# Attention inside an encoder layer: part of the softmax row sums moved from VectorE to TensorE column tiles, and the key and value generation put in another order

## The chip, the cores and the metric

The kernel runs on the 8 cores of one Trainium2 chip. Each core has TensorE (matrix products into PSUM), VectorE, ScalarE, GpSimd (POOL) and DMA queues, which follow their own instruction streams in order and wait for each other through semaphores. The metric is the device time in microseconds of the slowest core; lower is better.

## The reference

One encoder layer, on x of 2 x 8192 x 1024. What matters here is the attention branch: 8 heads, query and key of 192 elements (128 plus 64 rotary), value of 128, keys and values expanded from a compressed row of 256.

```
kv = (rms_norm(c_kv, kv_norm_g) @ w_ukv).reshape(B, S, N_HEADS, QK_NOPE + V_DIM)
k_nope, v = kv[..., :QK_NOPE], kv[..., QK_NOPE:]
...
def attend(q_blk):
    s = jnp.einsum('bqhd,bkhd->bhqk', q_blk, k).astype(jnp.float32) * scale
    p = jax.nn.softmax(s, axis=-1).astype(v.dtype)
    return jnp.einsum('bhqk,bkhd->bqhd', p, v)
```

Ahead of it stand the projections of the input, and behind it a gated mixer, an output projection and a gated MLP with a convolution of width 3.

## The kernel before, in words

Each core holds 2048 queries of one sequence and all its 8192 keys. The change touches only the attention stage. That stage is one loop over 1024 **blocks** n = 64 b + kt. A **sweep** b (0 to 15) is one head (b // 2) and one half of the queries (1024 of them), and goes over 64 key tiles kt of 128 keys. A block is a 128x1024 score tile, keys on the partitions.

Per block: `scores` (L676) makes six matmuls on half of the array's rows each, into two PSUM banks; ScalarE's exponential (in `act_prog`, recorded at L959) writes the bf16 tile Pb[n % 6]; `values_1` (L696) and `values_2` (L710 on) make four half-array matmuls into banks 4 and 5. VectorE sums the probabilities: `add_pair` (L1418) adds the two tiles of a pair of blocks, 128x2048, into the f32 `accS`. At a sweep's end `fold` (L1430) makes 128x1024 of it, `take_b` (L1436) and ScalarE's `take_a` free banks 4 and 5, and six blocks later `sums` (L752) has TensorE add over the partitions with an f32 matrix of ones. ScalarE's `inverse` and VectorE's `normalise` (twelve blocks into the sweep) finish it.

Keys and values of the next head are **generated** on the way, in 16 groups of 512 keys a head: `make_1`, `make_2` on TensorE, `k_out` on ScalarE, which evacuates the key part, and `v_out` (L1413) on VectorE, which evacuates the value part. Counted from a sweep's start, `gen_step` puts them at blocks 8, 14, 22, 28, 36, 42, 50, 56 of an odd sweep and at 0, 6, 14, 20, 28, 34, 42, 48 of an even one; for the first head they come every four blocks.

Scores, generations and sums share three pairs of PSUM banks. They take turns in the order of the list USER, and `slot_free` (L663) lets TensorE write a pair only when its user three turns back has been read: by the exponential (`p_exp`), by both `k_out` and `v_out` (`k_ev`, `w_ev`), or by the logarithm in `inverse` (`p_ln`). The exponential of block n waits for the readers of block n-6: TensorE's values and VectorE's add (`p_acc`). The order on every engine is that of its loop in the text. TensorE goes in steps of two blocks: `make_1`, sums, scores n+3, values_1 of n-2 and n-1, `make_2`, scores n+4, values_2 of n-2 and n-1.

Of the kernel before, what the change touches and what calls it, by code (L numbers as in the profile page):

```python
# [8 lines left out]
BF16 = mybir.dt.bfloat16  # L9
# [3 lines left out]
ALU = mybir.AluOpType  # L13
# [7 lines left out]
H = 8  # L21
# [70 lines left out]
def build():  # L92
# [38 lines left out]
    def sem(name):  # L131
        return es.enter_context(nc.semaphore(name))
# [68 lines left out]
    vq = [mem.alloc(512, F32, "q") for _ in range(2)]  # L201
    mem.free("q", "late")

    KT = mem.alloc(S, BF16, "B")
    VV = mem.alloc(S, BF16, "B")
    NP = 6
# [77 lines left out]
    a_sqp, a_sqa, a_sqd, a_ss, a_lr, a_r, a_E, a_xn = [sem("a_" + n) for n in ("sqp", "sqa", "sqd", "ss", "lr", "r", "E", "xn")]  # L284
    a_prj, a_sqc, a_ssc, a_ls, a_s, a_kvn = [sem("a_" + n) for n in ("prj", "sqc", "ssc", "ls", "s", "kvn")]
    a_t, a_u, a_rt, a_sqr, a_krs, a_krc = [sem("a_" + n) for n in ("t", "u", "rt", "sqr", "krs", "krc")]
    a_tk, a_skn, a_red, a_nrm, a_rk = [sem("a_" + n) for n in ("tk", "skn", "red", "nrm", "rk")]
    b_q, b_sqq, b_cq, b_ssq, b_E = [sem("b_" + n) for n in ("q", "sqq", "cq", "ssq", "E")]
    q_mm, q_sq, q_ss, q_u, q_ln, q_rs, q_add, q_fin, q_rot = [sem("q_" + n) for n in ("mm", "sq", "ss", "u", "ln", "rs", "add", "fin", "rot")]

    d_halo = sem("d_halo")
    k_mm, k_ev, w_mm, w_ev = [sem(n) for n in ("k_mm", "k_ev", "w_mm", "w_ev")]
    d_qx, d_kx = sem("d_qx"), [sem("d_kx%d" % i) for i in range(2)]
    p_oca, p_fold = sem("p_oca"), sem("p_fold")
    p_s, p_exp, p_pv, p_acc, p_sa, p_v1a, p_v1b, p_v2a = [sem("p_" + n) for n in ("s", "exp", "pv", "acc", "sa", "v1a", "v1b", "v2a")]
    k_h1, w_h1 = sem("k_h1"), sem("w_h1")
    p_oc, p_sum, p_ln, p_inv, p_o = [sem("p_" + n) for n in ("oc", "sum", "ln", "inv", "o")]
# [30 lines left out]

    GEN_AT = {gen_step(h, g): (h, g) for h in range(H) for g in range(16) if h > 0 or g > 3}
    SUM_AT = {64 * b + 70: b for b in range(2 * H - 1)}  # L330
    TURN, USER = {}, []
    for _g in range(4):
        TURN[("g", _g)] = len(USER)
# [3 lines left out]
        USER.append(("s", _n))  # L337
    for _n in range(0, N_ALL, 2):
        _new = []
        if _n in GEN_AT:  # L340
            _new.append(("g", 16 * GEN_AT[_n][0] + GEN_AT[_n][1]))
        if _n in SUM_AT:
            _new.append(("b", SUM_AT[_n]))
        for _x in (_n + 3, _n + 4):
            if _x < N_ALL:
                _new.append(("s", _x))
        for _u in _new:
            TURN[_u] = len(USER)
            USER.append(_u)
# [130 lines left out]
    def pe_prog(e):  # L480
# [182 lines left out]
        def slot_free(kind, i):  # L663

            u = TURN[(kind, i)]
            if u >= 3:
                was, j = USER[u - 3]
                if was == "s":
                    e.wait_ge(p_exp, j + 1)
                elif was == "g":  # L670
                    e.wait_ge(k_ev, j + 1)
                    e.wait_ge(w_ev, j + 1)
                else:
                    e.wait_ge(p_ln, j + 1)

        def scores(n):  # L676
            b, kt = divmod(n, 64)
            h, qb = divmod(b, 2)
            q0 = qb * 1024
            qa, qc, qx = slice(q0, q0 + 512), slice(q0 + 512, q0 + 1024), slice(qb * 512, (qb + 1) * 512)  # L680
            ks = slice(kt * 128, (kt + 1) * 128)
            ba, bb = ring("s", n)
            sa, sb = PB[ba], PB[bb]
            slot_free("s", n)
            if qb == 0 and kt % 4 == 0:
                i = 16 * h + kt // 4
# [49 lines left out]
        def make_2(h, g):  # L736
            gs = slice(g * 512, (g + 1) * 512)
            bk, bv = ring("g", 16 * h + g)
            e.wait_ge(k_h1, 16 * h + g + 1)
            e.wait_ge(w_h1, 16 * h + g + 1)  # L740
            inst = None
            for c in range(2):
                for j in (0, 1) if c == 0 else (2, 3):
                    kk = slice(g * 512 + j * 128, g * 512 + (j + 1) * 128)
                    for cc in range(2):
                        inst = e.matmul(PB[bv][:, j * 128:(j + 1) * 128], lhsT=kvnT[LO, cc, kk], rhs=wkv[LO, cc, 1024 + h * 128:1152 + h * 128], start=False, stop=(cc == 1), skip_group_check=True)
                if c == 1:
                    inst.then_inc(w_mm, 1)
                inst = e.matmul(PB[bk], lhsT=wkv[HI, c, h * 128:(h + 1) * 128], rhs=kvnT[HI, c, gs], start=False, stop=(c == 1), skip_group_check=True)  # L749
            inst.then_inc(k_mm, 1)  # L750

        def sums(b, ba, bb):  # L752
            e.wait_ge(p_fold, b + 1)
            e.matmul(PB[ba], lhsT=onesf, rhs=accF[:, 0:512], start=True, stop=True)
            e.matmul(PB[bb], lhsT=onesf, rhs=accF[:, 512:1024], start=True, stop=True).then_inc(p_sum, 1)

        for g in range(4):
            make_1(0, g)
            make_2(0, g)
        e.wait_ge(d_qx, 256)  # L760
        for n in range(3):
            scores(n)
        for n in range(0, N_ALL, 2):
            if n in GEN_AT:
                make_1(*GEN_AT[n])
            if n in SUM_AT:
                slot_free("b", SUM_AT[n])
                sums(SUM_AT[n], *ring("b", SUM_AT[n]))
            if n + 3 < N_ALL:
                scores(n + 3)  # L770
            if n > 0:
                values_1(n - 2)
                values_1(n - 1)
            if n in GEN_AT:
                make_2(*GEN_AT[n])
            if n + 4 < N_ALL:
                scores(n + 4)
            if n > 0:
                values_2(n - 2)
                values_2(n - 1)  # L780
# [176 lines left out]
    def act_prog(e):  # L957
        def act(out, in_, func, **kw):
            return e.activation(out=out, in_=in_, func=func, **kw)  # L959
# [101 lines left out]
        q_eps(4)  # L1061
        phase_end(e, PH_KEYS)
        e.wait_ge(a_nrm, 1)
        act(rstdk, rstdk, AF.Ln, scale=1.0 / 192.0, bias=epsc).then_inc(a_rk, 1)
        e.wait_ge(a_rk, 1)
        act(rstdk, rstdk, AF.Exp, scale=-0.5, bias=lnsc)

        def q_squares(i):
# [28 lines left out]
        def k_out(h, g):  # L1097
            i = 16 * h + g
            e.wait_ge(k_mm, i + 1)
            act(KT[:, g * 512:(g + 1) * 512], PB[ring("g", i)[0]], AF.Identity).then_inc(k_ev, 1)  # L1100
# [17 lines left out]
        for n in range(N_ALL):  # L1118
            b, kt = divmod(n, 64)
            h = b // 2  # L1120
            ba, bb = ring("s", n)
            e.wait_ge(p_sa, n + 1)
            e.wait_ge(p_s, n + 1)
            if n >= NP:
                e.wait_ge(p_pv, n - NP + 1)
                e.wait_ge(p_v2a, n - NP + 1)
                e.wait_ge(p_acc, (n - NP) // 2 + 1)
            act(Pb[n % NP], psum[:, ba * 512:(ba + 2) * 512], AF.Exp, scale=rstdk[:, kt * 8 + h:kt * 8 + h + 1]).then_inc(p_exp, 1)
            if n - 2 in GEN_AT:
                k_out(*GEN_AT[n - 2])  # L1130
            if b > 0 and kt == 2:
                take_a(b - 1)
            if n - 3 in SUM_AT:
                inverse(SUM_AT[n - 3], ring("b", SUM_AT[n - 3])[0])
# [75 lines left out]
    def dve_prog(e):  # L1210
# [178 lines left out]

        e.wait_ge(e_qa, 1)  # L1390
        e.memset(qrh[64:128, :], 0.0)
        e.tensor_copy(out=qabs, in_=PB[0][:, 0:32]).then_inc(e_qab, 1)
        for i in range(2):
            e.wait_ge(e_s, i + 1)
# [23 lines left out]
        def add_pair(n):  # L1418
            b, kt = divmod(n, 64)
            i = n % NP  # L1420
            e.wait_ge(p_exp, n + 2)
            if kt == 0:
                if b > 0:
                    e.wait_ge(p_fold, b)
                e.tensor_copy(out=accS, in_=Pall[:, i * 1024:(i + 2) * 1024]).then_inc(p_acc, 1)
            else:
                e.wait_ge(p_acc, n // 2)
                tt(accS, Pall[:, i * 1024:(i + 2) * 1024], accS, ALU.add).then_inc(p_acc, 1)

        def fold(b):  # L1430
            e.wait_ge(p_acc, 32 * (b + 1))
            if b > 0:
                e.wait_ge(p_sum, b)
            tt(accF, accS[:, 0:1024], accS[:, 1024:2048], ALU.add).then_inc(p_fold, 1)
# [15 lines left out]
            v_out(0, g)  # L1450
        for n in range(0, N_ALL, 2):
            b, kt = divmod(n, 64)
            if n in GEN_AT:
                v_out(*GEN_AT[n])
            if kt == 0 and b > 0:
                fold(b - 1)
                take_b(b - 1)
            add_pair(n)
            if n - 6 in SUM_AT:
                normalise(SUM_AT[n - 6])  # L1460
        fold(2 * H - 1)
# [446 lines left out]
```

## Time and profile before

| what | value |
|---|---|
| three runs | 2857.48, 2862.2, 2975.96 us, median 2862.2 |
| profiled execution | 2863.1 us |
| its span, slowest core (core 2) | 2861.6 us (all cores 2841.6 to 2861.6) |
| busy: TensorE, VectorE, ScalarE, POOL | 88%, 71%, 58%, 17% |
| mean granted clock of TensorE | 0.964 |
| attention, first to last exponential of core 2 | 475.9 to 1834.1 us |

The busy shares are averages over stages. In the 40 slices of the page attention is the long stretch in which TensorE and VectorE show nines and ScalarE eights. The records of matmuls have modelled ends and overlap, so TensorE's pace is read from the starts of its matmuls, not from its busy time.

### The profile page before, as it was taken

What the parts mean: (1) busy time and instruction counts of PE and PEld (TensorE: products, weight loads), DVE (VectorE), ACT (ScalarE), POOL (GpSimd) and SP (SyncE); (2) the same over time, 40 slices, a digit from 0 to 9 for tenths busy, and PEclk for the clock granted to TensorE, in tenths of its full rate; (3) what the DMA queues carried; (4) which work ended last, traced back from release to release, by engine and by line L of the source; (5) the groups of instructions that cost most, each with busy time, mean ns of one, the idle gap of its engine ahead of it and who ended that gap; (6) DMA issues with size and microseconds to landing.
All of it is one profiled execution on the core that took longest, in us unless ns stands there. A gap on an engine that the chain in (4) does not pass through costs nothing.

```text
span 2861.6 us, 58710 instructions; the slowest of 8 cores (2841.6 to 2861.6 us)
## 1 busy us (share of the span) xinstructions
PE 2525.0 (88%) x19562; PEld 1249.5 (44%) x19562; DVE 2023.9 (71%) x1789; ACT 1650.3 (58%) x1815; POOL 484.5 (17%) x431
## 2 busy tenths in 40 slices
PE   3876777999999999999999999798599989989989
PEld 1332235555454554545455454344244434444434
DVE  3766685999999999999999999745111157734871
ACT  2753573888888888888888888632011124412430
POOL 3632170000000000000000000024222223421440
PEclk9998897999999999999999999899799999999999
DMA  8853102000000000000000003110733234574645
GB/s 137 128 131 126 41 1 52 18 16 16 11 16 11 17 15 13 17 11 15 13 17 17 11 15 68 29 50 1 103 30 30 44 82 55 72 113 86 74 65 120
DMA packets 152138, 134.75 MB, mean 47 GB/s; under 512 B 42672, under 2 KB 131888, under 8 KB 151600
## 3 DMA queue, kind: packets, MB, share of 16 engines
q0 software_dynamic: 100480, 66.89, 18.3%
q1 hardware_dynamic: 51376, 64.11, 7.8%
q8 instruction: 176, 2.88, 0.4%
q14 instruction: 106, 0.87, 0.1%
HBM read 159.57 MB, written 13.11 MB: 60 GB/s over the span
## 4 chain that ended last, share of the span: by engine, by line
PE 44%; DVE 36%; issue 10%; DMA 5%; ACT 4%; POOL 1%; DVEq 1%; SPq 0%; ACTq 0%; POOLq 0%
DVE big L1222 27%; PE psum L319 25%; DVE big L1213 5%; PE psum L949 5%; ACT big L959 4%; DMA big<-wup 2%; PE psum L689 2%; PE psum L709 2%; PE psum L693 2%; PE psum L691 2%; PE psum L718 2%; DVE big L1306 1%; DMA big<-wC 1%; DVE big L1416 1%; DMA big<-posp 1%
## 5 line engine op out<-in xcount | busy, mean ns | idle before, releaser
L959 ACT ACTIVATE big<-psum,big 128x1024 bf16<-128x1024 f32 (+3 forms) x1143 | 1197.5, 1113 | 353.6 <-PE psum L319 281.9
L319 PE MATMUL psum<-big 128*128 128x512 bf16 (+3 forms) x5510 | 1049.1, 346 | 222.8 <-ACT big L959 47.9
L1222 DVE TENSOR_TENSOR big<-big 128x2048 f32<-128x2048 bf16 (+4 forms) x558 | 1195.6, 2145 | 65.7 <-ACT big L959 13.3
L319 PEld LDWEIGHTS psum<-big 128*128 128x128 bf16 x5510 | 464.5, 99 | 795.1 <-issue 316.6
L959 ACT ACTIVATE big<-psum 128x1024 bf16<-128x1024 f32 (+7 forms) x461 | 318.3, 713 | 587.6 <-PE psum L319 428.0
L689 PE MATMUL psum<-big 64*128 64x512 bf16 x1024 | 386.4, 377 | 38.9 <-DVE big L1416 25.6
L1222 DVE TENSOR_TENSOR big<-psum,big 128x512 f32<-128x512 f32 (+2 forms) x170 | 96.2, 600 | 416.0 <-ACT big L959 228.3
L690 PE MATMUL psum<-big 64*128 64x512 bf16 x1024 | 389.6, 380 | 0.0
L692 PE MATMUL psum<-big 64*128 64x512 bf16 x1024 | 386.4, 377 | 0.0
L694 PE MATMUL psum<-big 64*128 64x512 bf16 x1024 | 386.3, 377 | 0.0
L693 PE MATMUL psum<-big 64*128 64x512 bf16 x1024 | 385.8, 377 | 0.0
L691 PE MATMUL psum<-big 64*128 64x512 bf16 x1024 | 385.7, 377 | 0.0
L1213 DVE SCALAR_TENSOR_TENSOR big<-psum,big 128x1023 f32<-128x1023 f32 (+5 forms) x435 | 355.4, 842 | 34.9 <-ACT big L959 11.8
L1639 POOL TENSOR_TENSOR big<-big 128x512 bf16<-128x512 f32 (+7 forms) x227 | 257.5, 1151 | 545.3 <-DVE big L1222 246.6
L709 PE MATMUL psum<-big 64*128 64x512 bf16 x1024 | 304.9, 378 | 25.9 <-DVE big L1440 25.3
L718 PE MATMUL psum<-big 64*128 64x512 bf16 x1024 | 305.2, 378 | 0.7 <-PE psum L710 0.7
L710 PE MATMUL psum<-big 64*128 64x512 bf16 x1024 | 305.3, 378 | 0.0
L719 PE MATMUL psum<-big 64*128 64x512 bf16 x1024 | 305.3, 378 | 0.0
L1645 POOL DMA_DIRECT2D big<-wC x8 | 4.2, 562 | 1309.0 <-PE psum L749 1309.0
L959 ACT ACTIVATE big<-big 128x512 f32<-128x512 f32 (+6 forms) x182 | 146.0, 819 | 92.9 <-DVE big L1222 53.6
L689 PEld LDWEIGHTS psum<-big 64*128 64x128 bf16 x1024 | 96.1, 94 | 201.6 <-issue 147.6
L709 PEld LDWEIGHTS psum<-big 64*128 64x128 bf16 x1024 | 95.8, 94 | 133.5 <-issue 37.1
(97 smaller groups left out, 2262.2 us busy)
## 6 DMA issues: line engine op xcount, KB each, us to landing
big<-wup POOLq DMA_DIRECT2D x44, 512.0 KB, 6.3
big<-big SPq DMA_DIRECT2D x320, 64.0 KB, 2.0
big<-xkv POOLq DMA_DIRECT2D x12, 1024.0 KB, 18.7
big<-wdn POOLq DMA_DIRECT2D x16, 704.0 KB, 8.8
big<-xkv SPq DMA_DIRECT2D x4, 2048.0 KB, 9.5
big<-xq SPq DMA_DIRECT2D x4, 2048.0 KB, 17.9
out<-big SPq DMA_DIRECT2D x16, 512.0 KB, 8.0
xn_keep<-big SPq DMA_DIRECT2D x4, 1024.0 KB, 10.1
```

The lines of the kernel that those rows point to most:

```text
L319: inst = e.matmul(out, lhsT=l, rhs=rh, start=(i == 0), stop=(i == len(pairs) - 1))
L689: e.matmul(sa, lhsT=RT[LO, ks], rhs=QR[LO, h, qx], start=True, stop=False, skip_group_check=True)
L690: e.matmul(sb, lhsT=RT[HI, ks], rhs=QR[HI, h, qx], start=True, stop=False, skip_group_check=True)
L691: e.matmul(sa, lhsT=KT[LO, ks], rhs=QN[LO, h, qa], start=False, stop=False, skip_group_check=True)
L692: e.matmul(sb, lhsT=KT[HI, ks], rhs=QN[HI, h, qc], start=False, stop=False, skip_group_check=True)
L693: e.matmul(sa, lhsT=KX[LO, ks], rhs=QX[LO, h, qx], start=False, stop=True, skip_group_check=True).then_inc(p_sa, 1)
L694: e.matmul(sb, lhsT=KX[HI, ks], rhs=QX[HI, h, qx], start=False, stop=True, skip_group_check=True).then_inc(p_s, 1)
L709: e.matmul(PB[4], lhsT=VV[LO, ks], rhs=Pb[n % NP][LO, 0:512], start=first, stop=False, skip_group_check=True).then_inc(p_v1a, 1)
L718: e.matmul(PB[5], lhsT=VV[LO, ks], rhs=Pb[n % NP][LO, 512:1024], start=False, stop=end, skip_group_check=True).then_inc(p_v2a, 1)
L959: return e.activation(out=out, in_=in_, func=func, **kw)
L1213: return e.scalar_tensor_tensor(out=out, in0=in0, scalar=scalar, in1=in1, op0=op0, op1=op1)
L1222: return e.tensor_tensor(out=out, in0=in0, in1=in1, op=op)
```

## The change

In each sweep, four groups of four blocks (those that begin at blocks 8, 22, 40 and 56) are no longer added by `add_pair`. Instead, at the start of the step four blocks later, TensorE multiplies each of the four tiles by a bf16 matrix of 32 columns whose first column is ones, in 128x32 column tiles: four matmuls of 512 columns into the first bank of a pair and four into the second, each on its own 32 partitions. VectorE's `add_columns` adds these two banks into the first half of `accS`, ahead of the step's `add_pair`. The group takes a turn in the ring of PSUM pairs ("c"), and the exponential of a block six later waits for the column matmuls (`p_col`) in place of the add.

The order of a generation moves too: `make_2` from behind `values_1` to ahead of it, `k_out` from behind exponential n+2 to behind exponential n+3, and `v_out` from ahead of `add_pair(n)` (and of fold and take) to behind it.

```diff
+    COL = [64 * _b + _i for _b in range(2 * H) for _i in (8, 22, 40, 56)]
+    COL_AT = {_m + 4: _m for _m in COL}
+    COL_NO = {_m + _i: _c for _c, _m in enumerate(COL) for _i in range(4)}
...
     for _n in range(0, N_ALL, 2):
         _new = []
+        if _n in COL_AT:
+            _new.append(("c", COL_AT[_n]))
...
+                elif was == "c":
+                    e.wait_ge(p_acc, ACC_NO[("c", j)] + 1)
...
+        def columns(m):
+            ba, bb = ring("c", m)
+            slot_free("c", m)
+            e.wait_ge(p_exp, m + 4)
+            for i in range(4):
+                qs = slice(32 * i, 32 * i + 32)
+                p = Pb[(m + i) % NP]
+                e.matmul(PB[ba][qs, :], lhsT=ones32, rhs=p[:, 0:512], start=True, stop=True)
+            for i in range(4):
+                qs = slice(32 * i, 32 * i + 32)
+                p = Pb[(m + i) % NP]
+                inst = e.matmul(PB[bb][qs, :], lhsT=ones32, rhs=p[:, 512:1024], start=True, stop=True)
+                inst.then_inc(p_col, 1)
...
         for n in range(0, N_ALL, 2):
+            if n in COL_AT:
+                columns(COL_AT[n])
             if n in GEN_AT:
                 make_1(*GEN_AT[n])
...
             if n + 3 < N_ALL:
                 scores(n + 3)
+            if n in GEN_AT:
+                make_2(*GEN_AT[n])
             if n > 0:
                 values_1(n - 2)
                 values_1(n - 1)
-            if n in GEN_AT:
-                make_2(*GEN_AT[n])
...
-                e.wait_ge(p_acc, (n - NP) // 2 + 1)
+                if n - NP in COL_NO:
+                    e.wait_ge(p_col, 4 * COL_NO[n - NP] + 4)
+                else:
+                    e.wait_ge(p_acc, ACC_NO[(n - NP) // 2 * 2] + 1)
...
-            if n - 2 in GEN_AT:
-                k_out(*GEN_AT[n - 2])
+            if n - 3 in GEN_AT:
+                k_out(*GEN_AT[n - 3])
...
+        def add_columns(m):
+            ba, bb = ring("c", m)
+            e.wait_ge(p_col, 4 * COL_NO[m] + 4)
+            e.wait_ge(p_acc, ACC_NO[("c", m)])
+            tt(accS[:, 0:1024], psum[:, ba * 512:(ba + 2) * 512], accS[:, 0:1024], ALU.add).then_inc(p_acc, 1)
...
-            if n in GEN_AT:
-                v_out(*GEN_AT[n])
             if kt == 0 and b > 0:
                 fold(b - 1)
                 take_b(b - 1)
-            add_pair(n)
+            if n in COL_AT:
+                add_columns(COL_AT[n])
+            if n not in COL_NO:
+                add_pair(n)
+            if n in GEN_AT:
+                v_out(*GEN_AT[n])
```

VectorE before, from the end of sweep 13 into sweep 14. L1416 is `v_out`, L1222 on 128x2048 the pair adds, L1222 on 128x1024 first the fold and then the normalisation, L1440 `take_b`, L1425 the copy that begins a sweep.

```order
L1416 CAST big<-psum 128x512 [waits w_mm]
L1222 TENSOR_TENSOR big<-big 128x1024 [waits p_acc,p_sum]
L1440 COPY big<-psum 128x512 [waits p_v2a,p_o]
L1425 CAST big<-big 128x2048 [waits p_exp,p_fold]
L1222 TENSOR_TENSOR big<-big 128x2048 [waits p_exp,p_acc] x2
L1416 CAST big<-psum 128x512 [waits w_mm]
L1222 TENSOR_TENSOR big<-big 128x2048 [waits p_exp,p_acc] x4
L1222 TENSOR_TENSOR big<-big 128x1024 [waits p_inv,p_oca,p_oc]
L1416 CAST big<-psum 128x512 [waits w_mm]
```

VectorE now, at the same place. L1454 is `v_out`, L1258 the adds (that from PSUM is `add_columns`), L1484 `take_b`, L1463 the copy.

```order
L1258 TENSOR_TENSOR big<-big 128x1024 [waits p_acc,p_sum]
L1484 COPY big<-psum 128x512 [waits p_v2a,p_o]
L1463 CAST big<-big 128x2048 [waits p_exp,p_fold]
L1454 CAST big<-psum 128x512 [waits w_mm]
L1258 TENSOR_TENSOR big<-big 128x2048 [waits p_exp,p_acc] x3
L1454 CAST big<-psum 128x512 [waits w_mm]
L1258 TENSOR_TENSOR big<-psum,big 128x1024 [waits p_col,p_acc]
L1258 TENSOR_TENSOR big<-big 128x2048 [waits p_exp,p_acc]
L1258 TENSOR_TENSOR big<-big 128x1024 [waits p_inv,p_oca,p_oc]
L1258 TENSOR_TENSOR big<-big 128x2048 [waits p_exp,p_acc]
L1454 CAST big<-psum 128x512 [waits w_mm]
```

The `v_out` of step 0 stood ahead of the fold and stands behind the copy. That of step 14 stood ahead of pair add 14 and now stands behind the column add, pair add 12, the normalisation and pair add 14; pair adds 8 and 10 are gone.

TensorE now, at steps 26 and 28 of sweep 14. L781 and L785 are the column matmuls, L706 to L711 the scores, L726 and L735 begin `values_1` and `values_2`, L744 and L750 are `make_1`, L763 and L766 `make_2`.

```order
L781 MATMUL psum<-big 32x512 [waits p_exp]
L781 MATMUL psum<-big 32x512 x3
L785 MATMUL psum<-big 32x512 x4
L706 MATMUL psum<-big 128x512 [waits p_exp]
...
L726 MATMUL psum<-big 128x512 [waits p_exp,w_ev,p_v2a,p_pv]
...
L744 MATMUL psum<-big 128x512 [waits p_acc]
L750 MATMUL psum<-big 128x128 x4
...
L763 MATMUL psum<-big 128x128 [waits k_h1,w_h1]
...
L706 MATMUL psum<-big 128x512 [waits p_exp,k_ev,d_kx0]
```

The column matmuls come first in their step, `make_1` of step 28 takes the pair of banks that the column add has read, and `make_2` now follows one set of scores after `make_1`, ahead of the values.

## Rows read from the trace of the kernel before

**Rows 1.** Windows cut at sweep starts: us, busy (x instructions) by engine, PEclk, DMA.
```profile
647.00:732.00 85.00, 81.42 (x820) 43.84 (x818) 79.74 (x44) 73.60 (x77) 0.00 (x0) 1.00 0.06 14
...
903.00:988.00 85.00, 79.45 (x800) 42.63 (x796) 79.39 (x44) 73.50 (x76) 0.00 (x0) 1.00 0.06 14
...
1584.00:1671.00 87.00, 81.55 (x803) 43.26 (x800) 79.63 (x44) 73.96 (x76) 0.00 (x0) 0.98 0.06 14
```
**Rows 2.** Groups, 647 to 1671 us: count | busy us, mean ns | idle before <-releasers.
```profile
L1222 DVE TENSOR_TENSOR big<-big 128x2048 f32<-128x2048 bf16 x372 | 851.8, 2290 | 32.9 <-ACT big L959 4.4
...
L1222 DVE TENSOR_TENSOR big<-big 128x1024 f32<-128x1024 f32 x12 | 14.6, 1220 | 1.0 <-DVE big L1222 1.0
```
**Rows 3.** Timeline of VectorE, 1395 to 1401: start, us, what, [idle before <-releaser].
```profile
1392.95 7.08 DVE L1222 TENSOR_TENSOR big<-big 128x2048 f32<-128x2048 bf16 x3
1399.95 0.69 DVE L1416 CAST big<-psum 128x512 bf16<-128x512 f32 x1
1400.55 2.28 DVE L1222 TENSOR_TENSOR big<-big 128x2048 f32<-128x2048 bf16 x1
```
**Rows 4.** Timeline of TensorE, 1308.4 to 1311.2, blocks without a generation.
```profile
1308.90 0.38 PE L689 MATMUL psum<-big 64*128 64x512 bf16 x1
1308.92 0.38 PE L690 MATMUL psum<-big 64*128 64x512 bf16 x1
...
1309.98 0.38 PE L689 MATMUL psum<-big 64*128 64x512 bf16 x1
...
1311.06 0.38 PE L689 MATMUL psum<-big 64*128 64x512 bf16 x1
```
**Rows 5.** Timeline of TensorE, 1304.3 to 1308.3, a step with a generation.
```profile
1304.55 0.38 PE L727 MATMUL psum<-big 64*128 64x512 bf16 x1
...
1307.38 0.38 PE L719 MATMUL psum<-big 64*128 64x512 bf16 x1
```
**Rows 6.** Timeline of ScalarE, 1303.2 to 1309.5: `k_out`, then exponentials.
```profile
1306.79 0.60 ACT L959 ACTIVATE big<-psum 128x512 bf16<-128x512 f32 x1 [0.90 <-PE psum L749]
1307.29 3.12 ACT L959 ACTIVATE big<-psum,big 128x1024 bf16<-128x1024 f32 x3
```
**Rows 7.** Timeline of VectorE, 1417 to 1445, the start of odd sweep 11.
```profile
1432.97 0.69 DVE L1416 CAST big<-psum 128x512 bf16<-128x512 f32 x1 [3.05 <-PE psum L746]
1433.57 8.21 DVE L1222 TENSOR_TENSOR big<-big 128x2048 f32<-128x2048 bf16 x4
1441.70 0.68 DVE L1416 CAST big<-psum 128x512 bf16<-128x512 f32 x1
```
**Rows 8.** Timeline of VectorE, 1498 to 1521, the start of even sweep 12.
```profile
1515.04 0.69 DVE L1416 CAST big<-psum 128x512 bf16<-128x512 f32 x1 [2.26 <-PE psum L746]
```
**Rows 9.** Timeline of TensorE, 90 to 93 us, full-array matmuls ahead of attention.
```profile
89.70 3.62 PE L319 MATMUL psum<-big 128*128 128x512 bf16 x16
```
**Rows 10.** Timeline of TensorE, 1424.6 to 1428.2, into and out of the row sums.
```profile
1425.21 0.38 PE L719 MATMUL psum<-big 64*128 64x512 bf16 x1
1425.52 1.12 PE L754 MATMUL psum<-big 128*128 128x512 f32 x2
...
1427.44 0.39 PE L689 MATMUL psum<-big 64*128 64x512 bf16 x1
```
**Rows 11.** Timeline of TensorE, 1417 to 1445, its waits at the start of sweep 11.
```profile
1421.74 0.37 PE L709 MATMUL psum<-big 64*128 64x512 bf16 x1 [2.37 <-DVE big L1440]
...
1430.75 0.37 PE L727 MATMUL psum<-big 64*128 64x512 bf16 x1 [0.98 <-ACT big L959]
...
1442.53 0.37 PE L689 MATMUL psum<-big 64*128 64x512 bf16 x1 [1.00 <-DVE big L1416]
```
**Rows 12.** Windows after the wait between sweeps, sweeps 1 and 5; the last three columns again clock, DMA.
```profile
566.00:570.00 4.00, 2.75 (x14) 1.32 (x16) 3.90 (x4) 1.80 (x2) 0.00 (x0) 0.66 0.00 0
...
907.00:911.00 4.00, 1.63 (x16) 0.83 (x14) 3.72 (x5) 3.28 (x4) 0.00 (x0) 1.00 0.01 2
```
**Rows 13.** Waits, 647 to 1671 us: in total, times, longest us.
```profile
PE psum L689 <- DVE big L1416: 21.9, 48, 1.0
```

More of the change, by code:

```diff
@@ L202, in build @@
     mem.free("q", "late")
+    ones32 = mem.alloc(32, BF16, "B")
     KT = mem.alloc(S, BF16, "B")
@@ L286, in build @@
     a_t, a_u, a_rt, a_sqr, a_krs, a_krc = [sem("a_" + n) for n in ("t", "u", "rt", "sqr", "krs", "krc")]
-    a_tk, a_skn, a_red, a_nrm, a_rk = [sem("a_" + n) for n in ("tk", "skn", "red", "nrm", "rk")]
+    a_tk, a_skn, a_red, a_nrm = [sem("a_" + n) for n in ("tk", "skn", "red", "nrm")]
     b_q, b_sqq, b_cq, b_ssq, b_E = [sem("b_" + n) for n in ("q", "sqq", "cq", "ssq", "E")]
@@ L293, in build @@
     d_qx, d_kx = sem("d_qx"), [sem("d_kx%d" % i) for i in range(2)]
-    p_oca, p_fold = sem("p_oca"), sem("p_fold")
+    p_oca, p_fold, p_col = sem("p_oca"), sem("p_fold"), sem("p_col")
     p_s, p_exp, p_pv, p_acc, p_sa, p_v1a, p_v1b, p_v2a = [sem("p_" + n) for n in ("s", "exp", "pv", "acc", "sa", "v1a", "v1b", "v2a")]
@@ L330, in build @@
     SUM_AT = {64 * b + 70: b for b in range(2 * H - 1)}
+    COL = [64 * _b + _i for _b in range(2 * H) for _i in (8, 22, 40, 56)]
+    COL_AT = {_m + 4: _m for _m in COL}
+    COL_NO = {_m + _i: _c for _c, _m in enumerate(COL) for _i in range(4)}
+    ACC_NO, FOLD_AT = {}, []
+    for _n in range(0, N_ALL, 2):
+        if _n % 64 == 0 and _n > 0:
+            FOLD_AT.append(len(ACC_NO))
+        if _n in COL_AT:
+            ACC_NO[("c", COL_AT[_n])] = len(ACC_NO)
+        if _n not in COL_NO:
+            ACC_NO[_n] = len(ACC_NO)
+    FOLD_AT.append(len(ACC_NO))
     TURN, USER = {}, []
@@ L339, in build @@
         _new = []
+        if _n in COL_AT:
+            _new.append(("c", COL_AT[_n]))
         if _n in GEN_AT:
@@ L1063, in act_prog @@
         e.wait_ge(a_nrm, 1)
-        act(rstdk, rstdk, AF.Ln, scale=1.0 / 192.0, bias=epsc).then_inc(a_rk, 1)
-        e.wait_ge(a_rk, 1)
+        act(rstdk, rstdk, AF.Ln, scale=1.0 / 192.0, bias=epsc).then_inc(a_nrm, 1)
+        e.wait_ge(a_nrm, 2)
         act(rstdk, rstdk, AF.Exp, scale=-0.5, bias=lnsc)
@@ L1391, in dve_prog @@
         e.memset(qrh[64:128, :], 0.0)
+        e.memset(ones32[:, 1:32], 0.0)
+        e.memset(ones32[:, 0:1], 1.0)
         e.tensor_copy(out=qabs, in_=PB[0][:, 0:32]).then_inc(e_qab, 1)
@@ L1426, in add_pair @@
             else:
-                e.wait_ge(p_acc, n // 2)
+                e.wait_ge(p_acc, ACC_NO[n])
                 tt(accS, Pall[:, i * 1024:(i + 2) * 1024], accS, ALU.add).then_inc(p_acc, 1)
+        def add_columns(m):
[3 more added lines that the diff above has]
+            tt(accS[:, 0:1024], psum[:, ba * 512:(ba + 2) * 512], accS[:, 0:1024], ALU.add).then_inc(p_acc, 1)
         def fold(b):
-            e.wait_ge(p_acc, 32 * (b + 1))
+            e.wait_ge(p_acc, FOLD_AT[b])
             if b > 0:
```

## The prediction

> **What bounds the kernel now.** The windows cut at the first exponential of each sweep [rows 1] come first: twelve sweeps from 647 to 1671 us take 1024 us, so a head (an even and an odd sweep of 64 blocks, counted from 0) takes 170.7 us, and VectorE is busy for some 93% of it. The groups of instructions [rows 2] say with what: one 128x2048 add for each pair of blocks, 2.29 us. VectorE's timeline [rows 3] gives the pitch: three adds take 7.08 us, so one starts (7.08 - 2.29) / 2 = 2.395 us after the other, and an evacuation of V (`v_out`) between two adds costs only 0.4 us more: 2.21 from the third add to the evacuation, 0.60 from there to the next, in place of 2.395.
>
> TensorE's timeline [rows 4] gives its own pitch: scores start at 1308.90, 1309.98 and 1311.06, so a pair of blocks takes 2.16 us. A pair of blocks with a generation [rows 5] runs from 1304.55 to 0.22 after the last start at 1307.38: 3.05 us, 0.87 for `make_1` and `make_2`. Exponentials can start every 1.0 us [rows 6]. So per sweep: VectorE 31 adds x 2.395 + 8 x 0.4 + the copy 1.3 + fold, take and normalise 3.1 = 81.9 us, and it is idle 3.05 us at the row sums of an odd sweep [rows 7] and 2.26 at those of an even one [rows 8]. That gives 84 to 85, which is the sweep; an odd one at a lower clock takes 86. TensorE: 64 x 1.08 + 8 x 0.87 + sums 2.0 = 78. VectorE bounds, but only by 4 us a sweep. Gain is limited by that from the start.
>
> **What is removed.** Eight of 32 pair adds a sweep, 8 x 2.395 = 19.2 us, against four adds of 128x1024 out of PSUM; the nearest row is the f32 add of that size, 1.22 us [rows 2], 1.33 with the 0.10 between dependent adds. VectorE falls to 81.9 - 19.2 + 5.3 = 68.0 us a sweep.
>
> **What is added on TensorE.** Eight 32-column matmuls a group, 64 groups in all. No row shows column tiles. Lower bound: four run side by side as two half-array ones do (starts 0.02 us apart [rows 4], a pair each 0.216), 2 x 0.216 = 0.43 us. Upper bound: one after another, 8 x 0.216 = 1.73 us, the pitch of sixteen full-array matmuls in 3.62 us [rows 9]. The change of tile shape adds to both: into the row sums 1425.21 to 1425.52 is 0.31 in place of 0.216 (0.09), and about as much out [rows 10]. I take 0.62, since adjacent tiles do overlap in this kernel.
> The Trainium skill, TensorEngine Tiling (Array Packing), section Key Properties, says that changing the tiling mode drains the array. By that rule each change would cost the rest of a matmul, 0.38 - 0.216 = 0.16, so 0.75 a group and 64 x 0.13 = 8 us more; the row with 0.09 stands against a full drain, and I keep 0.62.
>
> The group delays a second thing. Exponential n+2 writes over a block that the column matmuls read, so it starts when they end, T + 0.88 (T is TensorE's start of step n), and ends at T + 2.0; scores n+4 take its PSUM slot and start at T + 2.1 where TensorE would reach them at T + 1.7. So a column step takes 3.16 us in place of 2.16: 1.0 a group.
>
> **What is moved.** `v_out` now stands behind `add_pair(n)`, and TensorE's scores n+5 take the slot of the generation and wait for it. Without lag of VectorE, add n starts at T, `v_out` ends at T + 2.21 + 0.69 = T + 2.9, and scores n+5 start 0.14 later, just when TensorE gets there (T + 3.05). Any lag of VectorE is therefore paid in full by TensorE. And the column add makes a lag: it is first on VectorE, waits for the column matmuls until T + 0.88, runs 1.33, and add n starts at T + 2.2 where its exponentials were ready at T. VectorE idled for the removed pairs just before, so their time is not used but spent waiting. The next generation comes one or two steps later:
> - step 12 has columns, the add, the normalisation (1.2) and step 14 a second add and a `v_out`: add 14 starts at 12's T + 5.6, which is 2.4 after step 14's T. TensorE waits 2.4, in each sweep. The row for this [rows 7, 11]: the normalisation ahead of `v_out` at 1441.70 already makes the scores at 1442.53 wait 1.00.
> - step 26 columns, 28 generation: add 28 at 26's T + 4.6, lag 1.4, in each sweep.
> - step 44 columns, then generation at 48 (even sweep): lag 1.6, at 50 (odd): 1.9.
> - the generations at 20, 34 (even) and 36 (odd), three adds after the last wait: 0.3, 0.3, 0.5. Sum 2 x 2.4 + 2 x 1.4 + 1.6 + 1.9 + 1.1 = 12.2 us a head.
> - at the seven others `k_out`, now behind exponential n+3, ends at about T + 3.15: 0.2 each, 1.4 a head. That ScalarE no longer idles 0.90 ahead of `k_out` [rows 6] is worth nothing while it is no bound.
>
> Between sweeps, into an odd one: fold and take follow the last add without the old lag, TensorE waits 1.0 in place of 2.37 [rows 11]. Into an even one `v_out` of step 0 stands behind fold, take and copy: 2.8. Together 3.8 a head. Around the sums the wait of `make_1` for the logarithm, 0.98, stays in the odd sweep, 0.7 more behind it, and 1.2 in the even one: 2.9.
>
> **The sum**, one head, on TensorE: 128 x 1.08 = 138.2; 16 generations x 0.87 = 13.9; sums 2 x 2.0 = 4.0; column groups 8 x 1.0 = 8.0; waits 12.2 + 1.4 + 3.8 + 2.9 = 20.3. Total 184.4, against 170.7: +13.7 us, seven heads +96. Of the remaining two sweeps, the first (twelve generations four blocks apart) loses some 4, the last (none) gains some 2: +2. The profiled execution took 2863.1 us (median of the runs 2862.2, so they agree): 2863 + 98 = **2961 us**. Nothing outside attention changes. The granted clock falls to 1.2 GHz for a moment after the 2.4 us wait between sweeps [rows 12], in most heads and not in all [rows 1]; 86 against 85 us. Waits of that size become three a head in place of one, so 0 to +16 us more; I take 0 and keep the 16 for the range.
>
> **Rivals.**
> 1. Column tiles run one after another: +1.3 us on each of 64 steps, +83: 3044 us. For it: all four read all 128 rows, and each needs its own weights. The Trainium skill, TensorE: Matmul & The Clock Gate, section The mechanism, says a weight load overlaps matmuls in flight only when the row group differs. Against: full-array matmuls with a load each keep 0.216 [rows 9], so loads are hidden here on common rows. Chance 0.15.
> 2. The lag does not reach TensorE: column matmuls are sent early enough, the stalls of 12.2 a head shrink to under 3, and the waits between sweeps to 2. Then a head is 164.1 + 1.4 + 3 + 2 + 2.9 = 173.4, or, with the column step at 0.7, 171: 2863 to 2885 us, no change. What speaks for it: 21.9 us of waits on `v_out` stand in the trace already [rows 13] and would go. Chance 0.26.
> 3. The other side, faster: VectorE's 14 us a sweep come free and TensorE follows at its own load. The mechanism is the pair pitch: it has to fall from 2.395 to 2.16 in all stretches, with column steps at 0.43 and no lag. A head is 138.2 + 13.9 + 4.0 + 3.4 + 3 = 162.5, 8.2 x 7 = 57 less: 2806. It needs a column step that doesn't delay exponential n+2, against the wait that its code has. Chance of anything below 2850: 0.08; of below 2805: 0.03.
> 4. The forecast, columns concurrent and lag paid, 2915 to 3000: 0.51.
>
> **Numbers.** The kernel can be told from no change beyond about 2% (57 us), so same is 2806 to 2919. Slower takes the forecast nearly whole (0.49) and rival 1 (0.15) and little else; same takes rival 2, the part of 3 above 2806, and the low end of the forecast: 0.33. Slower 0.64, faster 0.03. The range goes from 2855, below rival 2's low end, to 3050, which takes in rival 1 with the upper bound of the column price.
>
> **What would show it.** Right: steady pair pitch 2.16 with exponentials waiting for TensorE; VectorE under 80% of a sweep; waits of 2 to 3 us on the scores' first matmul for `v_out` at steps 14, 1 to 2 at 28, 48, 50; a column step of some 3.1 us. Column price: eight starts within 0.7 us (concurrent) or 1.8 (rival 1). Wrong: scores n+5 that don't wait for `v_out`, or a VectorE that is still back to back between column groups.

## The result, and the profile after

The changed kernel takes 1.046 times the time of the kernel before (95% interval 1.044 to 1.048): slower, by about 132 us. It took 2987.86 and 2994.75 us, the kernel before 2853.38 to 2862.2. (Two more runs of the changed kernel took 3229.3 and 3336.44 us in a slower state of the chip that also meets the kernel before; runs in that state are left out here and in all that follows.) The profiled execution took 2994.75 us, its slowest core 2993.2.

The page of the changed kernel, its first part:

```profile
span 2993.2 us, 59554 instructions; the slowest of 8 cores (2957.9 to 2993.2 us)
PE 2567.4 (86%) x19956; PEld 1247.7 (42%) x20074; DVE 1813.0 (61%) x1727; ACT 1679.9 (56%) x1815; POOL 482.0 (16%) x431
```

VectorE (DVE) lost 211 us of work and the program took 132 us longer. On this core attention, from the start of the first exponential to the end of the last, takes 1493.7 us where before it took 1359.2 on core 2: all of the loss is there. The windows cut at sweep starts answer to [rows 1]:

```profile
760.00:853.00 93.00, 83.05 (x838) 42.16 (x836) 66.08 (x40) 75.32 (x75) 0.00 (x0) 1.00 0.05 13
...
1609.00:1704.00 95.00, 84.00 (x836) 43.28 (x832) 65.40 (x40) 75.04 (x75) 0.00 (x0) 0.98 0.05 13
```

A sweep takes 93 to 95 us and VectorE is busy for 65 to 67 of them, where the prediction's sum, with the short gaps between adds, had 68.0. So the relief came as computed, and the time did not follow. The groups of instructions from 665 to 1799 us, which answer to [rows 2], show the new work and who waits:

```profile
L1258 DVE TENSOR_TENSOR big<-big 128x2048 f32<-128x2048 bf16 x277 | 634.3, 2290 | 43.8 <-ACT big L992 27.2 <-DVE big L1258 0.5
L706 PE MATMUL psum<-big 64*128 64x512 bf16 x769 | 291.6, 379 | 112.9 <-DVE big L1454 82.4 <-ACT big L992 27.4 <-DMA big<-big 3.0
...
L1258 DVE TENSOR_TENSOR big<-psum,big 128x1024 f32<-128x1024 f32 x48 | 58.8, 1225 | 203.7 <-PE psum L785 203.7
```

Read the idle times. VectorE waits 203.7 us in 48 column adds (4.2 each) for the column matmuls, and TensorE's first score matmul waits 82.4 us for `v_out` (L1454), where before it waited 21.9 [rows 13]. Here are both in one place: VectorE's timeline of the changed kernel at steps 12 to 16 of sweep 12,

```profile
1634.38 1.22 DVE L1258 TENSOR_TENSOR big<-psum,big 128x1024 f32<-128x1024 f32 x1 [7.31 <-PE psum L785]
1635.70 5.63 DVE L1258 TENSOR_TENSOR big<-big 128x2048 f32<-128x2048 bf16 x3
1641.25 0.68 DVE L1454 CAST big<-psum 128x512 bf16<-128x512 f32 x1
```

and TensorE's waits in the same stretch:

```profile
1635.77 0.37 PE L706 MATMUL psum<-big 64*128 64x512 bf16 x1 [0.47 <-ACT big L992]
1642.08 0.37 PE L706 MATMUL psum<-big 64*128 64x512 bf16 x1 [2.02 <-DVE big L1454]
```

VectorE idles 7.31 us up to the column add. Then pair add 12, the normalisation and pair add 14 (the three in 5.63 us, in one row under the first one's shape) stand ahead of `v_out`, and TensorE, whose next scores take the pair of banks that `v_out` reads, waits 2.02 us for it.

The table below is worked out from the starts of TensorE's matmuls: the mean time from the start of one step to the start of the next, in sweeps 2 to 13 of the slowest core, in us. The forecast column is added up from the prediction's terms.

| step | before | forecast | changed |
|---|---|---|---|
| plain step | 2.16 | 2.16 | 2.16 |
| column step 26 | 2.16 | 3.16 | 3.14 |
| 14, even / odd | 3.37 / 4.20 | 5.45 | 5.18 / 5.40 |
| 28, even / odd | 3.45 / 3.28 | 4.45 | 4.51 / 4.51 |
| 48 (even), 50 (odd) | 3.28, 3.52 | 4.65, 4.95 | 4.49, 4.98 |
| 20, 34 (even), 36 (odd) | 3.28, 3.28, 3.58 | 3.35, 3.35, 3.55 | 3.55, 3.63, 3.77 |
| 22, 42, 56 (odd) | 3.52, 3.28, 3.34 | 3.25 | 3.48, 3.58, 3.45 |
| 0 (even) | 3.52 | 5.85 | 5.95 |
| 2 (odd), between sweeps | 5.65 | 3.2 | 3.21 |
| 2 (even) | 3.35 | 2.16 | 2.93 |
| 6, even / odd, sums | 6.96 / 5.22 | 6.25 / 5.2 | 6.53 / 5.22 |

The six middle heads of the slowest core, core 6, average 189.0 us (187.2 to 191.1); on core 2, with fewer moments of the lower clock, they average 187.7. The forecast was 184.4.

The column matmuls themselves, in TensorE's timeline of the changed kernel:

```profile
1604.59 0.38 PE L735 MATMUL psum<-big 64*128 64x512 bf16 x1
...
1604.91 0.40 PE L781 MATMUL psum<-big 128*32 128x512 bf16 x4
1605.14 0.39 PE L785 MATMUL psum<-big 128*32 128x512 bf16 x4
1605.46 0.39 PE L706 MATMUL psum<-big 64*128 64x512 bf16 x1
...
1607.36 0.37 PE L706 MATMUL psum<-big 64*128 64x512 bf16 x1 [0.64 <-ACT big L992]
```

Four matmuls are merged in a row of 0.40 us: they run side by side (their starts are 3 to 4 ns apart in the trace), and the next four follow 0.23 us later. From the last values matmul to the next scores are 0.87 us, 0.65 more than 0.216. The forecast took 0.62. The second set of scores then waits 0.64 for the exponential.

### The profile page after: what moved, and what is told of

Read it like the earlier page. It is cut to its first block, busy times and chain, and to the rows that moved or that the text cites. A ratio compares the mean times of both kernels' runs of the same rounds, so it can differ in the third digit from the quotient of the medians.

```text
span 2993.2 us, 59554 instructions; the slowest of 8 cores (2957.9 to 2993.2 us)
## 1 busy us (share of the span) xinstructions
PE 2567.4 (86%) x19956; PEld 1247.7 (42%) x20074; DVE 1813.0 (61%) x1727; ACT 1679.9 (56%) x1815; POOL 482.0 (16%) x431
## 4 chain that ended last, share of the span: by engine, by line
PE 61%; DVE 13%; issue 10%; ACT 9%; DMA 6%; POOL 1%; DVEq 0%; SPq 0%; ACTq 0%; POOLq 0%; another core or an unknown queue 0%
PE psum L320 24%; ACT big L992 8%; PE psum L706 6%; PE psum L735 5%; PE psum L710 5%; PE psum L708 5%; PE psum L982 5%; DVE big L1249 5%; DVE big L1258 4%; PE psum L726 4%; DMA big<-wup 2%; DMA big<-xkv 2%; DVE big L1454 2%; DMA big<-big 1%; DVE big L1342 1%
## 5 line engine op out<-in xcount | busy, mean ns | idle before, releaser
L992 ACT ACTIVATE big<-psum,big 128x1024 bf16<-128x1024 f32 (+3 forms) x1143 | 1231.4, 1107 | 553.1 <-PE psum L320 281.8
L1258 DVE TENSOR_TENSOR big<-big 128x2048 f32<-128x2048 bf16 (+5 forms) x430 | 900.7, 2101 | 81.2 <-ACT big L992 40.6
L1258 DVE TENSOR_TENSOR big<-psum,big 128x512 f32<-128x512 f32 (+3 forms) x234 | 174.6, 770 | 680.7 <-PE psum L785 268.1
L706 PE MATMUL psum<-big 64*128 64x512 bf16 x1024 | 387.8, 379 | 142.5 <-DVE big L1454 99.4
L711 PE MATMUL psum<-big 64*128 64x512 bf16 x1024 | 388.1, 379 | 0.0
L726 PE MATMUL psum<-big 64*128 64x512 bf16 x1024 | 305.3, 378 | 6.5 <-DVE big L1484 6.0
L735 PE MATMUL psum<-big 64*128 64x512 bf16 x1024 | 304.8, 378 | 0.7 <-PE psum L727 0.7
L706 PEld LDWEIGHTS psum<-big 64*128 64x128 bf16 x1024 | 96.0, 94 | 338.2 <-issue 275.6
L1454 DVE CAST big<-psum 128x512 bf16<-128x512 f32 x128 | 87.8, 686 | 112.9 <-PE psum L763 112.9
```

Of the source, the lines that this page charges most:

```text
L726: e.matmul(PB[4], lhsT=VV[LO, ks], rhs=Pb[n % NP][LO, 0:512], start=first, stop=False, skip_group_check=True).then_inc(p_v1a, 1)
L735: e.matmul(PB[5], lhsT=VV[LO, ks], rhs=Pb[n % NP][LO, 512:1024], start=False, stop=end, skip_group_check=True).then_inc(p_v2a, 1)
L1258: return e.tensor_tensor(out=out, in0=in0, in1=in1, op=op)
```

## The experiments

The theory (A): the loss comes from VectorE standing at the column add with pair adds and `v_out` queued behind it, so that `v_out` is late for TensorE. The main rival (B): the column matmuls and their turn in the ring are the cost. Ratios below are against the kernel before, in runs on the same chip, with 95% intervals.

**e1_cols_only.** Column groups, with the generation in the order of before.

```diff
             if n > 0:
                 values_1(n - 2)
                 values_1(n - 1)
+            if n in GEN_AT:
+                make_2(*GEN_AT[n])
...
+            if n - 2 in GEN_AT:
+                k_out(*GEN_AT[n - 2])
...
+            if n in GEN_AT:
+                v_out(*GEN_AT[n])
             if kt == 0 and b > 0:
                 fold(b - 1)
                 take_b(b - 1)
```

> Column groups as in the change, but the generation in the order of the kernel before (make_2 behind values_1, k_out behind exponential n+2, v_out first in its step). Theory A (the loss comes from v_out standing behind the column add and pair adds): the waits at steps 14, 28, 48 and 50 shrink to 0.3 us or less; a head takes about 171 us, as before, since the shorter waits between sweeps pay for the column steps; 2855 to 2885 us. Theory B (column matmuls and their turn in the ring are the cost): each of 64 column steps adds its 1.0 us in full, 2925 us or more. If both add up: near 2920 to 2995.

Ratio 1.0112 (1.0084 to 1.0139), 2890.17 to 2896.77 us: 32 us slower than before, some 100 us faster than the changed kernel. Steps 14 fell to 3.10 and 3.22, steps 28 to 3.10 and 3.11, steps 48 and 50 to 3.15 and 3.16. The column steps kept theirs (26 at 3.14). The waits shrink as theory A said, theory B's 2925 is too much, and the time lies 5 to 12 us above A's range: the column groups do cost something by themselves. A middle head takes 173.8 us, where 171 was expected, and the first sweep, with twelve generations, 94.1 in place of 84.5.

**e2_order_only.** The order of the change, no column groups.

```diff
-    COL = [64 * _b + _i for _b in range(2 * H) for _i in (8, 22, 40, 56)]
+    COL = [64 * _b + _i for _b in range(2 * H) for _i in ()]
```

> The order of the change without any column group. Theory A: without column adds VectorE's lag stays short, because each wait of the scores for v_out resets it; every generation step waits 0.3 to 0.5 us as before, the wait into an even sweep is longer, that into an odd one shorter; 2850 to 2880 us. Rival (the order alone is the cost, whatever the columns do): waits for v_out of 2 us at most generations, 2920 us or more.

Ratio 1.0116 (1.0086 to 1.0146), 2890.85 to 2898.96 us: 33 us slower, again just above the range. Most generation steps wait moderately (3.5 to 3.8 us), but step 14, with the normalisation queued too, takes 5.21 in even sweeps and 4.47 in odd ones, and step 0 of even sweeps 5.95. So the order alone is not free, and neither the rival's 2920 nor A's 2880 is met. The two parts add up to 65 us, and the changed kernel loses 132: half of the loss is there only when both are.

**e3_v_ahead.** The changed kernel with `v_out` first in its step.

```diff
+            if n in GEN_AT:
+                v_out(*GEN_AT[n])
             if kt == 0 and b > 0:
                 fold(b - 1)
                 take_b(b - 1)
             if n in COL_AT:
                 add_columns(COL_AT[n])
             if n not in COL_NO:
                 add_pair(n)
-            if n in GEN_AT:
-                v_out(*GEN_AT[n])
```

> The changed kernel with one edit: v_out stands first in its step again. Theory A: steps 14, 28, 48, 50 lose their long waits (2.1 + 2.35 + 2 x 1.2 + 1.0 + 1.5 a head) and the step 0 of even sweeps 1.2; about 10 us a head, so 2915 to 2935 us; what stays is k_out behind exponential n+3. Theory B: no more than 20 us gained, 2970 us or more.

Ratio 1.0237 (1.0212 to 1.0261), 2926.38 to 2930.59 us, in theory A's range. Half of the loss is the place of this one call. VectorE and TensorE of this kernel at the same steps of sweep 12 as above:

```profile
1573.45 1.22 DVE L1258 TENSOR_TENSOR big<-psum,big 128x1024 f32<-128x1024 f32 x1 [5.12 <-PE psum L785]
1574.78 3.43 DVE L1258 TENSOR_TENSOR big<-big 128x2048 f32<-128x2048 bf16 x2
1578.12 0.68 DVE L1454 CAST big<-psum 128x512 bf16<-128x512 f32 x1
```

```profile
1574.84 0.37 PE L706 MATMUL psum<-big 64*128 64x512 bf16 x1 [0.48 <-ACT big L992]
1579.33 0.37 PE L706 MATMUL psum<-big 64*128 64x512 bf16 x1 [0.19 <-ACT big L992]
```

One pair add fewer stands ahead of `v_out`; TensorE waits 0.19 for ScalarE where it waited 2.02 for VectorE. Waits for `v_out` are 0.4 us in all in the middle of attention. In their place TensorE waits 50.1 us for ScalarE, by this line of the waits (total, times, longest):

```profile
PE psum L706 <- ACT big L992: 50.1, 122, 2.5
```

The generation steps from 14 on now take 3.41 to 3.6: `k_out` behind exponential n+3. One part of the expectation missed: step 0 of even sweeps was to lose 1.2 us and fell only from 5.95 to 5.74. ScalarE and then TensorE there, at the start of sweep 12:

```profile
1554.94 0.60 ACT L992 ACTIVATE big<-psum 128x512 f32<-128x512 f32 x1 [2.08 <-PE psum L736]
1555.44 1.11 ACT L992 ACTIVATE big<-psum,big 128x1024 bf16<-128x1024 f32 x1
1556.43 0.60 ACT L992 ACTIVATE big<-psum 128x512 bf16<-128x512 f32 x1
```

```profile
1557.29 0.37 PE L706 MATMUL psum<-big 64*128 64x512 bf16 x1 [2.51 <-ACT big L992]
```

The three rows of ScalarE are `take_a`, exponential 3 and `k_out`. Behind exponential n+3, `k_out` also stands behind `take_a`, which waits for the last values of the old sweep, and holds TensorE 2.51 us although `v_out` is done. In e1, where `k_out` stands ahead of `take_a`, this step takes 3.11. What is left between e3 and e1, about 36 us, is `k_out` and `make_2`, which differ between them; no run here parts the two.

**e4_take_first.** The kernel before with one edit, to test the waits between sweeps.

```diff
             if kt == 0 and b > 0:
-                fold(b - 1)
                 take_b(b - 1)
+                fold(b - 1)
```

> The kernel before with take_b ahead of fold at each sweep's end. If TensorE's waits between sweeps (2.37 into an odd, 1.0 into an even sweep) are the queue of fold and take behind the last add, they shrink by about 1.1 each, 15 times, and the clock no longer falls there: 2833 to 2848 us. If VectorE bounds the whole sweep, the 17 us come back as waits elsewhere: within 5 us of before.

Ratio 0.9932 (0.9908 to 0.9955), 2834.73 to 2841.71 us and one run of 2860.48: as expected. TensorE's wait into an odd sweep, 2.37 in [rows 11], in this kernel's timeline:

```profile
1399.15 0.37 PE L709 MATMUL psum<-big 64*128 64x512 bf16 x1 [0.97 <-DVE big L1440]
```

It is 1.4 us shorter, and the step takes 3.3 in place of 5.65 us. The rest is the clock: before, this step took 4.70 us in middle sweeps without a fall and 6.12 in those with one. On none of the eight cores does the granted clock fall between 500 and 1790 us, where before it fell 5 or 6 times on each.

**e5_cols_np8.** e1 with eight probability tiles.

```diff
-    NP = 6
+    NP = 8
...
-    Ot = mem.alloc(1024, F32, "B")
+    Ot = mem.alloc(1024, BF16, "B")
```

> e1_cols_only with eight probability tiles in place of six, so that exponential n+2 no longer writes over a tile that the column matmuls read (its output tile Ot is bf16 to make room in SBUF). If that wait is 0.35 to 0.4 of a column step, the steps fall from 3.14 to about 2.8 and the steps ahead of them from 2.27 to 2.16; some 29 us less than e1, 2858 to 2872 us. Rival (the column matmuls, the change of tile shape and the turn in the ring are all of it): the steps stay above 3.0 and the time above 2880 us.

Ratio 1.0077 (1.0054 to 1.0099), against e1's 1.0112: some 10 us less where 29 were expected, 2874.64 to 2886.84 us, which is around the rival's bound of 2880. The steps decide against the rival all the same. Step 26 in TensorE's timeline of e5, then of e1:

```profile
1554.47 0.40 PE L781 MATMUL psum<-big 128*32 128x512 bf16 x4
...
1556.11 0.38 PE L706 MATMUL psum<-big 64*128 64x512 bf16 x1
...
1557.19 0.38 PE L744 MATMUL psum<-big 64*128 64x512 bf16 x1
```

```profile
1565.12 0.40 PE L781 MATMUL psum<-big 128*32 128x512 bf16 x4
...
1567.19 0.37 PE L706 MATMUL psum<-big 64*128 64x512 bf16 x1 [0.27 <-ACT big L992]
...
1568.27 0.38 PE L744 MATMUL psum<-big 64*128 64x512 bf16 x1
```

The wait of the second scores is gone and the step takes 2.72 in place of 3.15 us: 0.43, as the forecast's 0.4. But not every column step gained that (44: from 3.36 and 3.13 to 3.10 and 2.92), and the steps ahead of them stayed at 2.27, where 2.16 was expected: those 0.11 us are the change of shape into the column matmuls, which falls at their end and does not depend on the number of probability tiles. Steps 14 grew from 3.10 and 3.22 to 3.32 and 3.67 and step 2 of odd sweeps from 3.22 to 3.52. So the column steps gave 2.9 us a head and 1.1 of it came back as other waits: a middle head takes 172.0 us, 1.8 less than e1. Whether the bf16 `Ot`, the second thing that e5 changes, has a part in that is not shown.

**e6_k_back.** The changed kernel with `k_out` back.

```diff
-            if n - 3 in GEN_AT:
-                k_out(*GEN_AT[n - 3])
+            if n - 2 in GEN_AT:
+                k_out(*GEN_AT[n - 2])
```

> The changed kernel with k_out behind exponential n+2 again, all else as changed. If k_out behind exponential n+3 is what makes generation steps without a VectorE lag 3.4 to 3.6 us long (steps 20, 22, 34, 36, 42, 56), they fall to about 3.2 and the long ones (14, 28, 48, 50) stay: 2 to 3 us a head, 2965 to 2980 us. Rival (v_out holds these too): no change, within 6 us of the changed kernel.

It took 2990.66 and 2993.69 us, the changed kernel 2987.86 and 2994.75: no gain, where 2965 to 2980 was expected; by the time alone the rival has it. The steps tell more. 22, 42 and 56 of odd sweeps fell from 3.48, 3.58 and 3.45 to 3.06, 3.17 and 3.04: there `k_out` was the limit, by 0.4 us. 20, 34 and 36 stayed at 3.55, 3.63 and 3.77: there it is `v_out`. And what was gained was given back in steps that follow a long wait: step 2 of even sweeps 2.93 to 3.62, step 16 of odd ones 2.72 to 2.96. That is the clock. Within attention the granted clock falls 10 or 11 times on each of e6's cores, once or twice on seven cores of the changed kernel. In the changed kernel one fall costs about 1.5 us (head 1 takes 187.1 us on cores without one in it and 188.4 to 188.7 on those with one), so nine more are an estimated 14 us, most of what `k_out` was to give.

**e7_take_norm.** e4 with the normalisation one step later.

```diff
-            if n - 6 in SUM_AT:
-                normalise(SUM_AT[n - 6])
+            if n - 8 in SUM_AT:
+                normalise(SUM_AT[n - 8])
```

> e4_take_first with the normalisation one step later, behind the v_out of step 14 in place of ahead of it. Step 14 of an odd sweep falls from 4.2 to about 3.3 us: 0.9 x 7, so 5 to 8 us less than e4, 2826 to 2838 us. If the wait only moves to the next generation: the time of e4.

Ratio 0.9948 (0.9930 to 0.9966), 2841.61 to 2845.57 us: not below e4. Step 14 of odd sweeps fell from 4.19 to 3.21, and the next generation, step 22, rose from 3.51 to 4.19, step 20 of even sweeps from 3.28 to 4.15. The wait moved. VectorE's work between two generations stayed the same.

**e8_col_last.** The changed kernel with the column add last in its step.

```diff
-            if n in COL_AT:
-                add_columns(COL_AT[n])
             if n not in COL_NO:
                 add_pair(n)
             if n in GEN_AT:
                 v_out(*GEN_AT[n])
+            if n in COL_AT:
+                add_columns(COL_AT[n])
```

(with the numbers of the adds in `ACC_NO` in the same order)

> The changed kernel with one edit: in its step the column add stands last on VectorE, behind the pair add and v_out, in place of first. If the loss at steps 14, 28, 48, 50 is VectorE waiting at the column add with pair adds queued behind it, these steps fall to about 4.1, 3.1, 3.5 and 4.0 us (from 5.2 to 5.4, 4.5, 4.5, 5.0), while the eight column steps grow by 0.5, since scores wait for the banks that the column add reads later: 3 to 4 us a head less, 2955 to 2975 us. Rival (only that v_out stands behind the pair adds, wherever the column add is): those steps stay within 0.3 of the changed kernel and the time rises by the 0.5 a column step, 3010 us or more.

Ratio 1.0413 (1.0395 to 1.0432), 2977.38 to 2979.84 us: some 13 us less than the changed kernel, 2 to 5 us short of the expectation. Steps 14, 28, 48 and 50 took 3.93, 3.4, 3.45 and 3.62, where 4.1, 3.1, 3.5 and 4.0 were expected and the changed kernel has 4.49 to 5.40. So it is the add's place at the head of the queue that makes `v_out` late. The column steps at 12, 26 and 60 rose by 0.6 to 0.9, most of them from 3.14 to 3.9 or 4.0, and not by 0.5; those at 44 stayed at 3.38 and 3.13. VectorE's timeline at step 12 of sweep 12 shows why:

```profile
1610.74 2.29 DVE L1258 TENSOR_TENSOR big<-big 128x2048 f32<-128x2048 bf16 x1 [6.92 <-ACT big L992]
1613.13 1.23 DVE L1258 TENSOR_TENSOR big<-psum,big 128x1024 f32<-128x1024 f32 x1
```

Step 12 began at 1610.24: pair add 12 starts 0.5 behind it, not at once as assumed, and the column add, for whose banks `make_1` at the head of step 14 waits, ends at 1614.36. Step 14 begins at 1614.50.

**e9_take_m2.** e4 with `make_2` ahead of `values_1`, the one part of the new order that puts nothing behind a wait.

```diff
+            if n in GEN_AT:
+                make_2(*GEN_AT[n])
             if n > 0:
                 values_1(n - 2)
                 values_1(n - 1)
-            if n in GEN_AT:
-                make_2(*GEN_AT[n])
```

> e4_take_first with make_2 ahead of values_1 as in the change (k_out and v_out stay where they were before). If make_2 gates anything, it is step 6 of even sweeps, where the sums stand in the same step: 7.2 there falls by 0.4 to 0.6, 3 to 5 us in all, 2829 to 2840 us. If VectorE's own pace sets the rest, nothing else moves.

Ratio 0.9879 (0.9862 to 0.9897), 2823.13 to 2827.99 us: 34 us faster than the kernel before and the fastest here, at or just below the low end of what was expected. Step 6 of even sweeps fell from 7.21 to 6.71 as forecast. What was not expected: step 14 of odd sweeps fell from 4.19 to 3.76, and the first sweep, where generations come every four blocks, from 84.5 to 79.8 us.

## Why the prediction was right

It forecast 2961 us, within 2855 to 3050, and slower; measured 2994.75 in the profile. It forecast a loss of 98 us where 132 came. The range is wide enough to hold rivals 1 and 2 as well, so it is the step table that speaks for the mechanism, not the time alone. The step that carried it is "what is moved": a `v_out` behind the pair add, with VectorE late after each column add. e3 takes it back and gains half the loss, e8 takes away the lag and the four steps fall, e1 and e2 show that neither part alone does it. Of the 132 us, some 63 are the place of `v_out`, some 36 `k_out` and `make_2` with `v_out` first, and 32 the column groups by themselves.

Point by point. **What bounds** was only half right. VectorE's pair pitch of 2.395 us holds within stretches of adds, yet the step table shows that TensorE ran its plain steps at its own 2.16 us already before and paid for VectorE only at generations (most of them 3.28 to 3.58 for 3.05, step 14 of odd sweeps 4.20) and between sweeps. So there was less to win than "4 us a sweep" sounds: 0.2 to 0.5 at most generations. **The column price** of 0.62 measured 0.65, four tiles side by side; rival 1, one after another, is out. As to the change of tile shape: 1604.59 to 1604.91 is 0.32 us in place of 0.216, and 1605.14 to 1605.46 again 0.32: about 0.1 each way, close to the 0.09 into the row sums [rows 10]. The Trainium skill, TensorEngine Tiling (Array Packing), section Key Properties, says that a change of tiling mode drains the array; for that the prediction's estimate was 0.16 each way, and the rows stay below it. The Trainium skill, TensorE: Matmul & The Clock Gate, section The mechanism, says that a weight load overlaps matmuls in flight only when the row group differs, and also that a load into the background weight buffer is pulled ahead. The trace goes against the first as the only condition: four column tiles, each with a load of its own and all on the same 128 rows, start 3 to 4 ns apart. **The delayed exponential** of 0.4 measured 0.43 (e5).

**What was mis-sized** is the waits that were summed to 20.3 us a head, and the price of the column groups: the measured heads exceed the sum by 3.3 (core 2) to 4.6 us (core 6). Four terms. The column groups were taken at 8.0 us a head and take 9.3 on core 2: most column steps have 3.14 and the step ahead 2.27 in place of 2.16, together 1.1 a group, and steps 12 and 44 of even and 60 of odd sweeps have 3.4. `k_out` behind exponential n+3 was taken at 0.2 us on seven steps; e6 shows 0.4 to 0.5 on five of them and nothing on the other two, steps 0 and 6 of even sweeps, which `v_out` or the sums hold as long. The generations at 20, 34 and 36 were taken 0.2 us short each. And the clock, taken at zero with 16 us kept in the range: on most cores it fell only once or twice in attention, less often than before, since the wait into odd sweeps had gone, but seven times on the slowest core, core 6, at about 1.5 us each. TensorE's wait into even sweep 12 on that core, and the window behind it:

```profile
1616.53 0.37 PE L706 MATMUL psum<-big 64*128 64x512 bf16 x1 [2.72 <-DVE big L1454]
```

```profile
1617.00:1621.00 4.00, 4.00 (x26) 1.90 (x24) 3.65 (x2) 2.29 (x3) 0.00 (x0) 0.60 0.14 33
```

A clock of 0.60 there is mostly the lower level, 1.2 GHz, after TensorE had waited 2.7 us. It is the 0.77 us that step 2 of even sweeps has over its forecast. The first sweep lost 7.5 us, not 4. The last, without generations, gained 1.9, as forecast: there, and in the wait into odd sweeps (5.65 to 3.21, in e1 too), the relief of VectorE paid.

**Right for half of the reason** is step 0 of even sweeps. The prediction gave its 2.8 us to `v_out` behind fold, take and copy, and 5.95 was measured for 5.85. But e3 shows that `k_out`, moved behind `take_a`, alone makes it 5.74. The prediction does not have that wait; its number came out because the two end close together (`k_out` at 1616.06, `v_out` at 1616.38 on core 6).

**Rival 2** (no change) fails at its condition. Its sum of 173.4 comes close to e1, which pays 173.8 a head: without the long waits the column groups cost 3 us a head more than they give back. **Rival 3** (faster) has no support in any run with columns.

What stays open: why e2 and e1 each lose about 10 us more than the hand-worked chain had, of which the first sweep of e1 (+9.6 us, one fall of the clock in it) is a part whose chain was not followed; how much of e2's loss is the clock, which falls 5 to 9 times a core there; and why e9's step 14 of odd sweeps gains 0.4.

## What to carry to other kernels

Where engines take turns through a short ring of buffers, work taken off the busiest one is worth only what the others wait for it at the turns: look at the step's length from start to start (2.16 here in most steps, whichever engine looked full), and at the few steps that are longer. Look hard at any call on which another engine waits (here `v_out`) if it stands behind one that itself waits for that engine, as the column add does: the relief turned into idle time ahead of the add, and the queue behind it was paid by TensorE. Check this on every engine that has to read the buffer: with `v_out` put right, `k_out` on ScalarE held step 0 nearly as long. Reordering two lines at the end of a sweep and one in its middle gave 1.2%. Moving a quarter of the adds lost 1.1% in the old order and 4.6% in the new one.

## What the runs showed of the hardware

- Four 128x32 column tiles with different moving data run side by side: eight matmuls of 512 columns add 0.65 us to TensorE, of which some 0.1 is for each of the two changes of shape.
- A wait of TensorE of 2.4 us between sweeps is followed by the lower clock in most heads of the kernel before (5 or 6 falls a core), one of 0.97 us in none (e4: no fall on any core in the whole stretch). After 2.0 to 2.7 us in the changed kernel it fell once or twice on seven cores and seven times on the eighth, in the same execution; in e6, with waits of that size at the same steps, 10 or 11 times on every core. A fall costs about 1.5 us.
- The f32 add of 128x1024 takes 1.225 us with one operand in PSUM, as 1.22 us with both in SBUF.
